# A second gate-matrix buffer, and a ring of six gathered rows in place of ten

**Trace summary.** The page is one execution under the profiler, slowest core; times in us unless marked ns, Lnnn a source line. Parts: engine busy times, 40 slices in busy tenths (PEclk is TensorE's granted clock), DMA queues, the critical chain, the costliest instruction groups (busy, mean ns, idle before and its releaser), DMA issues. The chain is left out here.

```text
span 3596.0 us, 47830 instructions
## 1 busy us (share of the span) xinstructions
PE 3272.9 (91%) x18306; PEld 2870.8 (80%) x18306; DVE 2466.6 (69%) x4437; ACT 1410.6 (39%) x2526; POOL 1369.3 (38%) x1028
## 2 busy tenths in 40 slices
PE   5899999799689999698999999999998989898988
PEld 2677777688568789598999999999997767776766
DVE  5134344368743378687888898888886777777777
ACT  3134444267621231135555655656542222222222
POOL 0000000000000000024567676565556888888884
PEclk7999999899889999899999999999999999999999
DMA  6411210111143311267999999999989999999997
GB/s 274 168 62 45 75 57 30 54 36 62 53 141 110 129 42 43 81 220 276 333 341 407 358 381 417 347 396 357 358 303 352 354 332 326 334 324 325 325 323 269
DMA packets 314883, 828.71 MB, mean 230 GB/s; under 512 B 35104, under 2 KB 115360, under 8 KB 309152
## 3 DMA queue, kind: packets, MB, share of 16 engines
q1 hardware_dynamic: 195872, 422.82, 32.5%
q0 software_dynamic: 118784, 402.85, 30.3%
HBM read 712.82 MB, written 112.72 MB: 230 GB/s over the span
## 5 line engine op out<-in xcount | busy, mean ns | idle before, releaser
L1643 POOL DMA_INDIRECT s_row<-in_u_rows,back_expert x256 | 372.4, 1455 | 1787.8 <-DVE back_expert L1816 1559.1
L84 PE MATMUL s_ps_a<-back_dense_hi,s_u_hi 128*128 128x384 f32 x2048 | 698.5, 341 | 34.3 <-DVE s_u_lo L1706 34.3
L86 PE MATMUL s_ps_a<-back_dense_hi,s_u_lo 128*128 128x384 f32 x2048 | 688.3, 336 | 0.0
L85 PE MATMUL s_ps_a<-back_dense_lo,s_u_hi 128*128 128x384 f32 x2048 | 687.3, 336 | 0.0
L84 PE MATMUL c_ps_y<-back_dense_hi 128*128 128x512 f32 x1024 | 415.8, 406 | 101.4 <-DVE back_dense_lo L2063 101.4
L2038 DVE SCALAR_TENSOR_TENSOR c_y<-c_row,c_w,c_y 128x1024 f32<-128x1024 f32 x256 | 328.5, 1283 | 191.3 <-DMA c_row<-in_v,back_expert 186.7
L1643 POOL DMA_INDIRECT s_row<-in_v,back_expert x256 | 340.9, 1332 | 226.5 <-DVE back_y L1840 163.5
L84 PEld LDWEIGHTS s_ps_a<-back_dense_hi,s_u_hi 128*128 128x128 f32 x2048 | 387.5, 189 | 34.5 <-issue 34.5
L85 PE MATMUL c_ps_y<-back_dense_lo,back_dense_hi 128*128 128x512 f32 x1024 | 410.5, 401 | 0.0
L86 PE MATMUL c_ps_y<-back_dense_hi,back_dense_lo 128*128 128x512 f32 x1024 | 410.4, 401 | 0.0
L85 PEld LDWEIGHTS s_ps_a<-back_dense_lo,s_u_hi 128*128 128x128 f32 x2048 | 387.4, 189 | 0.0
(11 more groups left out here) (331 smaller groups left out, 6501.0 us busy)
## 6 DMA issues: line engine op xcount, KB each, us to landing
s_u_raw<-in_u SPq DMA_DIRECT2D x128, 512.0 KB, 6.8
c_v_raw<-in_v SPq DMA_DIRECT2D x128, 512.0 KB, 6.8
act_scratch<-s_a SPq DMA_DIRECT2D x128, 384.0 KB, 6.5
gm_scratch<-s_gm SPq DMA_DIRECT2D x16, 2048.0 KB, 13.6
c_a<-act_scratch SPq DMA_DIRECT2D x128, 256.0 KB, 6.0
c_g<-gm_scratch SPq DMA_DIRECT2D x32, 1024.0 KB, 8.2
a_w<-in_w_ada SPq DMA_DIRECT2D x24, 1024.0 KB, 7.4
gate_scratch<-at_gate SPq DMA_DIRECT2D x32, 256.0 KB, 2.0
```

The source lines that it names most:

```text
L84: nc.tensor.matmul(out, w_hi, x_hi, start=first, stop=False)
L85: nc.tensor.matmul(out, w_hi, x_lo, start=False, stop=False)
L86: return nc.tensor.matmul(out, w_lo, x_hi, start=False, stop=last)
L1643: gp.indirect_dma_start(out=row[:, n % R], out_offset=None, in_=table, in_offset=bass.IndirectOffsetOnAxis(ap=keep.expert[:, g, k:k + 1], ...
```

**Timings so far.**

| | before |
|---|---|
| median of 3 runs | 3599.24 us (3597.82 to 3600.58) |
| profiled execution, its own time | 3597.82 us |
| span in the profile | 3596.0 us |
| TensorE busy | 3272.9 us (91%) |
| VectorE busy | 2466.6 us (69%) |
| ScalarE busy | 1410.6 us (39%) |
| GpSimd busy | 1369.3 us (38%) |
| DMA, read and written | 828.71 MB |

**Computes.**

```python
def peer(h, w_q, keys, u, v):                      # 1024 tokens, D = 1024
    q = (h @ w_q).reshape(B, S, PEER_HEADS, 2, PEER_HALF)
    s = jnp.einsum('bshpd,hpkd->bshpk', q, keys)
    top_s, top_i = lax.top_k(s, PEER_TOPK)         # 16 of 128, twice
    ...
    best_s, pos = lax.top_k(cand_s, PEER_TOPK)     # 16 of 16 x 16 pairs
    expert = jnp.take_along_axis(cand_i, pos, axis=-1)
    gate = jax.nn.softmax(best_s, axis=-1)
    ...
        act = jax.nn.gelu(jnp.einsum('td,thkd->thk', hc, u[ec]))
        return jnp.einsum('thk,thkd->td', gc * act, v[ec])
```

**Modification.** The tile `gm` gets two buffers, used by turns of the block number, each with a semaphore of its own for its store; ScalarE's first eviction into block b waits for the store of block b - 2 where it waited for that of block b - 1. This takes 16 KB more of each partition. The ring of gathered rows goes from 10 to 6 buffers, 16 KB less of each partition. Nothing else is changed.

```diff
-    R = 10
+    R = 6
...
-        gm = m.sb("gm", [P, NK, SPAN])
+        gm = m.sb("gm", [P, 2, NK, SPAN])
...
-        used, y_zero, dots_gelu, w_done, g_stored = (m.sem(x) for x in ("used", "y_zero", "dots_gelu", "w_done", "g_stored"))
-        u_in, a_stored = ([m.sem(f"{x}{b}") for b in range(2)] for x in ("u_in", "a_stored"))
+        used, y_zero, dots_gelu, w_done = (m.sem(x) for x in ("used", "y_zero", "dots_gelu", "w_done"))
+        u_in, a_stored, g_stored = ([m.sem(f"{x}{b}") for b in range(2)] for x in ("u_in", "a_stored", "g_stored"))
...
             def gates_out(b):
                 sp.wait_ge(g_copied, PER_BLOCK * (b + 1))
-                sp.dma_start(io["gm_scr"][b], gm[:]).then_inc(g_stored, 16)
+                sp.dma_start(io["gm_scr"][b], gm[:, b % 2]).then_inc(g_stored[b % 2], 16)
...
             for b in range(2):
                 sp.wait_ge(a_stored[b], 16 * (NK // 2))
-            sp.wait_ge(g_stored, 16 * blocks)
+                sp.wait_ge(g_stored[b], 16 * (blocks // 2))
...
                 b, at = g // PER_BLOCK, g % PER_BLOCK * GT
-                if at == 0 and b >= 1:
-                    act.wait_ge(g_stored, 16 * b)
+                if at == 0 and b >= 2:
+                    act.wait_ge(g_stored[b % 2], 16 * (b // 2))
                 act.wait_ge(g_ready, g + 1)
-                nc.scalar.activation(gm[:, :, at:at + GT], ps_g[:, g % 2].rearrange("p (i t) -> p i t", t=GT), ACT.Copy).then_inc(g_copied, 1)
+                nc.scalar.activation(gm[:, b % 2, :, at:at + GT], ps_g[:, g % 2].rearrange("p (i t) -> p i t", t=GT), ACT.Copy).then_inc(g_copied, 1)
```

**Predicted.** The prediction took TensorE to set the pace in the select stage. From 3599 us it took off 21 us for the second gm buffer and added 10 us for the ring: 3588 us, 8 in 10 between 3573 and 3608.

**After the run.** Slower: a run takes 0.8% more time than it did.

| | before | after |
|---|---|---|
| median | 3598.82 us (3597.82 to 3600.58, 4 runs) | 3630.14 us (3623.06 to 3637.96, 4 runs) |
| span in the profile | 3596.0 us | 3624.1 us |
| first to last gelu of the stage | 1211.2 us | 1228.2 us |
| last gelu's start to the end of the last row's use | 1.5 us | 11.7 us |
| from there to the end of the span | 855.4 us | 859.9 us |

The kernel is slower: ratio 1.008, 95% interval 1.0058 to 1.0101. The last three lines are worked out from the first and last starts of the gelu and of the last weighted sum (L1840, 1.3 us long) in the two traces. The two spans differ by 28.1 us: 17.0 lie inside the stage, 10.2 at its end and 4.5 behind it, and the profiled execution after began the stage 3.6 us sooner.

What follows compares the result with a forecast made beforehand.

Steps and rivals of the forecast that it cites:

- Step 1: In the select stage, the second gm buffer removes all 15 ScalarE waits for gm's store and gives TensorE 21 us.
- Step 2: In the select stage, six row buffers cannot sustain VectorE's bursts; its waits for rows grow to 80 to 150 us.
- Step 3: VectorE idles 20 of 150 us and runs a chunk or more ahead, absorbing most row waits; 5 us remain inside the stage.
- Step 4: Inside the stage, what remains falls in chunks with five or six rows, where a late u_lo makes TensorE wait; 5 us.
- Step 5: At the stage's end, after the last matmul, VectorE must still finish its rows: 5 us.
- The rival that was named: Five-row chunks: VectorE becomes slower, u_lo late, TensorE waits 1 us in about 30 chunks, longer end; 3610 us; slower 0.22.

**Why the prediction was wrong.**

The prediction was 3588 us (3573 to 3608): 21 us gained by the second gm buffer, 10 us lost by the ring of six. Measured were 3630.14 us. The direction of both terms was right. The step that failed is the price of the short ring: most of VectorE's late rows were to vanish in its idle time, and what was left was to cost 5 us inside the stage. It cost 50 us there.

**Main cause.** The ring of 6 gathered rows in place of 10 costs more than the second gm buffer gains. With two gm buffers, the kernel with ten rows took 3563.74 us and that with six 3630.14 us: 66 us for the ring. With one gm buffer, cutting the ring alone took 3597.45 to 3646.77 us: 49 us. The second buffer alone gained 34 us (3597.45 to 3563.74, ratio 0.9911 [0.9885, 0.9937]). 66 less 34 is the 32 us of the result; taken the other way round, 49 us for the ring less 17 us for the second buffer (3646.77 to 3630.14 us) give the same. The kernel with two gm buffers and ten rows also has tiles that share memory, which was not run by itself; the 49 and the 17 us are free of it.

**Step 1, the second buffer frees ScalarE of its 124.4 us of waits for the store: right, the size too small.** It was put at 21 us of the 25.2 us that TensorE waited. Inside the stage it gave 33 us: first to last gelu went from 1211.2 to 1178.2 us with ten rows. The 25.2 us of waits went entirely, and the same 7132 matmuls took 7.7 us less of TensorE's busy time (1183.45 to 1175.79 us), as its clock no longer fell behind such waits. TensorE's clock behind the longest of these waits, 10.46 us up to 1697.55, in the kernel before (length, busy us, granted clock as a share, DMA share, GB/s):

```profile
1680.00:1687.00 7.00, 7.00 (x44) 1.00 0.58 161
1697.50:1700.50 3.00, 2.96 (x12) 0.50 1.04 414
1700.50:1704.00 3.50, 3.50 (x16) 0.70 1.03 416
1704.00:1710.00 6.00, 6.00 (x39) 1.00 0.97 381
```

0.50 is the lower of the two levels, 1.2 of 2.4 GHz. 3.0 us at 0.50 and 3.5 us at 0.70 lose about 1.5 + 1.1 = 2.6 us of work on top of the wait. The Trainium skill, "TensorE: Matmul & The Clock Gate", Part 1, says that the throttled state is the default and that activity releases it; the trace agrees, with 0.50 right behind the wait and 1.00 from 1704 us on.

**Step 2, six buffers cannot feed VectorE's bursts, and its waits for rows grow to 80 to 150 us: right.** They grew from 23.6 us to 151.5 us. With eight rows and two gm buffers they were 62.9 us, with ten 27.1 us.

**Step 3, most of that is absorbed by VectorE's idle time, and 5 us are left inside the stage: this is the step that failed.** The forecast took as room the 20 of 150 us in which VectorE idled, 69.2 us of it in waits for ScalarE over the stage. A good part was absorbed, but the rest was not cheap. From ten to six rows with two gm buffers (1530 to 2780 us of the span) VectorE's waits for rows grew by 151.5 - 27.1 = 124.4 us, its waits for ScalarE and TensorE shrank by 102.8 - 19.0 = 83.8 us, and first to last gelu took 50 us more (1178.2 to 1228.2 us). Part of the room was also the price of the waits that the second buffer takes away: with one gm buffer it was 143.7 us, with two 102.8 us. But the amount of room does not decide. With the ring cut alone, beside one gm buffer, 88.4 us of such waits were left, and first to last gelu still took 1252.0 us where it took 1211.2 us. What counted was what the late rows held back (step 4). With eight rows the waits for rows grew by 36 us only, and the time was 3565.17 us, that of ten.

TensorE in the stage, from the first to the last gelu: before, after, with a third u_raw buffer and six rows, and with ten rows and two gm buffers (window: length, busy us, granted clock, DMA share, GB/s):

```profile
1527.90:2739.10 1211.20, 1183.45 (x7132) 0.99 0.92 346
1524.30:2752.50 1228.20, 1191.78 (x7132) 0.99 0.92 339
1525.40:2723.70 1198.30, 1183.09 (x7132) 0.99 0.92 348
1527.10:2705.30 1178.20, 1175.79 (x7132) 1.00 0.93 356
```

Against the kernel with ten rows, the 50 us of the ring of six are 34 us more in which TensorE stood still and 16 us more in which the same 7132 matmuls took longer.

**Step 4, the road to TensorE, a late u_lo in chunks with five or six rows: the main road was another.** TensorE waited only 5.4 us for u_lo. The forecast overlooked that u_lo also frees the u_raw buffer, of which there are two: a late row in front of u_lo delays the load of a later chunk, that load delays ScalarE (74.2 us in 33 waits), and ScalarE's order holds the gelu and the one-hot rows behind it. A third u_raw buffer, with six rows, took 30 us out of the stage and 39 us out of the kernel (3630.14 to 3591.39 us), though rows were still late by 125.1 us; with eight rows the same third buffer gained nothing (3565.17 and 3570.83 us). So it is shown that the loss goes through the load that u_lo holds back, and that this is the larger part of the loss in the stage: 21 of the 30 us are time in which TensorE stood still, 9 us are slower matmuls. With one gm buffer and six rows the same held load kept back the stores of gm behind it in the DMA queue, as the traces show it, and ScalarE waited 158.4 us for them where it waited 124.4 us; no run tested this by itself. The 20 us that are left with the third buffer (1178.2 to 1198.3 us) are 13 us of standing still, in waits for selections and one-hot rows that VectorE makes (15.1 us, against 2.4 us with ten rows), and 7 us of slower matmuls.

**Step 5, 5 us at the end, where VectorE must finish its rows: right in kind, half in size.** From the last gelu to the end of the last row it took 11.7 us, where it took 1.5 us before and the kernel with ten rows and two gm buffers took -0.5 us (the row was done before). The third u_raw buffer left it at 11.8 us; that fits, as no chunk follows that could wait for a load. The last gelu started at 2752.5 us, and VectorE had seven rows still to begin (VectorE after the change):

```profile
2747.93 7.64 DVE L1840 SCALAR_TENSOR_TENSOR back_y<-s_row,s_w,back_y 128x1024 f32<-128x1024 f32 x6 [0.52 <-DMA s_row<-in_v,back_expert]
2756.29 1.28 DVE L1840 SCALAR_TENSOR_TENSOR back_y<-s_row,s_w,back_y 128x1024 f32<-128x1024 f32 x1 [0.73 <-DMA s_row<-in_v,back_expert]
2758.32 1.28 DVE L1840 SCALAR_TENSOR_TENSOR back_y<-s_row,s_w,back_y 128x1024 f32<-128x1024 f32 x1 [0.75 <-DMA s_row<-in_v,back_expert]
2760.38 3.79 DVE L1840 SCALAR_TENSOR_TENSOR back_y<-s_row,s_w,back_y 128x1024 f32<-128x1024 f32 x3 [0.77 <-DMA s_row<-in_v,back_expert]
```

**The rival that was named**, VectorE as the slower engine in the chunks of five and six rows, with 3610 us, had the direction right and the road wrong: TensorE was to wait 1 us for u_lo in about 30 chunks. It waited for u_lo twice, 5.4 us together, and 31.0 us in 13 other places, and behind its longer waits it lost more to the lower clock.

The stage behind, with 859.9 us after and 855.4 us before, lay between 852.1 and 866.4 us in the kernels run here without following the ring; these few microseconds are no part of the explanation.

**What to carry to other kernels.**

Buffers that come out of one memory are to be priced against each other: here the last two of ten row buffers were worth nothing that could be measured (3563.74 and 3565.17 us), the next two 65 us, and the second output buffer 34 us. The sum of an engine's idle time does not say what lateness costs: with the ring cut alone 88.4 us of VectorE's waits for other engines were left, and the kernel still took 49 us more. Ask what every late instruction frees: not only the consumer of its result, but the buffer that it releases, the load that waits for that buffer, and what stands behind that load in its queue.

**What was not expected of the hardware.**

The gathers landed sooner with a shorter ring: the median from issue to landing was 8.9 us with ten rows and 8.3 us with six, both with one gm buffer; with two gm buffers it was 10.6 us with ten rows and 9.8 us with eight, and beside a third u_raw buffer 8.8 us with eight and 8.1 us with six. So the forecast's 8.9 us for a landing, taken from ten buffers, was a little too long for six. A wait need not be long to bring the lower clock: one of 6.35 us that ended at 2185.70 us after the change left TensorE at 0.50 for 3.3 us and at 0.79 for 4 more:

```profile
2185.70:2189.00 3.30, 3.30 (x13) 0.50 0.93 353
2189.00:2193.00 4.00, 4.00 (x21) 0.79 0.89 241
```
